# Logits of the last attention from fp32r parts in three products, and two token blocks made later

## What was changed

Queries and keys of the last attention are kept as two fp32r parts each. ScalarE writes the rounded part, and VectorE then subtracts it from the accumulator, writes the rest and frees the bank. The logits are three fp32r products instead of one fp32 product. The rests lie where the token blocks `t1` and `t2` were, so these blocks are made in the units `dz` 2, `dz` 3, `ga` 0 and `ga` 1 instead of `dq` 1 to `dk` 0. Two semaphores of the first block are merged into one.

```diff
-BY_DVE = ("gp", "gh", "pw", "az", "bz", "cz", "dz", "cx", "cb", "br", "w2", "bq")
+BY_DVE = ("gp", "gh", "pw", "az", "bz", "cz", "dz", "cx", "cb", "br", "w2", "bq", "dq", "dk")
...
-        fox_q, fox_k = at("fox_q", M, [P, 4, S]), at("fox_k", M + 8192, [P, 4, S])
+        fox_q_hi, fox_k_hi = at("fox_q_hi", M, [P, 4, S], f32r), at("fox_k_hi", M + 8192, [P, 4, S], f32r)
+        fox_q_lo, fox_k_lo = at("fox_q_lo", R_B, [P, 4, S], f32r), at("fox_k_lo", R_B + 8192, [P, 4, S], f32r)
...
-        x_squared, x0_made, x7_made = sem("x_squared"), sem("x0_made"), sem("x7_made")
+        x_squared, xT_ends_made = sem("x_squared"), sem("xT_ends_made")
...
                 if kind == "dq":
-                    copy_out(fox_q[:, j, :], r, freed["act"], scale=float(P) ** -0.5)
+                    copy_out(fox_q_hi[:, j, :], r, fox_hi_made, scale=float(P) ** -0.5)
                 if kind == "dk":
-                    copy_out(fox_k[:, j, :], r, freed["act"])
+                    copy_out(fox_k_hi[:, j, :], r, fox_hi_made)
...
-                if (kind, j) in (("dq", 2), ("dq", 3)):
-                    n = j - 1
+                if (kind, j) in (("dz", 3), ("ga", 0)):
+                    n = 1 if kind == "dz" else 2
                     act.wait_ge(t_step, T_STEP[n, "full"])
                     nc.scalar.activation(t_hi[n][:, :, :], t_full[n][:, :, :], ACT.Copy).then_inc(t_hi_made, 1)
...
-                if (kind, j) == ("dq", 1):
+                if (kind, j) == ("dz", 2):
                     dve.wait_ge(x2_saved, 16)
                     difference(full[1], rest[1], hi[0, 1], lo[0, 1], hi[0, 0], lo[0, 0])
-                if (kind, j) == ("dq", 2):
+                if (kind, j) == ("dz", 3):
                     dve.wait_ge(t_step, T_STEP[1, "full"])
...
-                if (kind, j) in (("dq", 3), ("dk", 0)):
-                    n = 1 if kind == "dq" else 2
+                if (kind, j) in (("ga", 0), ("ga", 1)):
+                    n = j + 1
                     dve.wait_ge(t_step, T_STEP[2, "full"])
                     dve.wait_ge(t_hi_made, n)
...
+                if kind == "dq":
+                    dve.wait_ge(fox_hi_made, j + 1)
+                    nc.vector.scalar_tensor_tensor(out=fox_q_lo[:, j, :], in0=acc[r % 4][:, :], scalar=float(P) ** -0.5,
+                                                   in1=fox_q_hi[:, j, :].bitcast(f32), op0=ALU.mult, op1=ALU.subtract)\
+                        .then_inc(freed["dve"], 1)
+                if kind == "dk":
+                    dve.wait_ge(fox_hi_made, j + 5)
+                    nc.vector.tensor_tensor(out=fox_k_lo[:, j, :], in0=acc[r % 4][:, :],
+                                            in1=fox_k_hi[:, j, :].bitcast(f32), op=ALU.subtract).then_inc(freed["dve"], 1)
...
-                    nc.tensor.matmul(ps[:, 0:w], fox_q[:, h, tok], fox_k[:, h, 0:w], start=True, stop=False)
+                    product(ps[:, 0:w], (fox_q_hi[:, h, tok], fox_q_lo[:, h, tok]),
+                            (fox_k_hi[:, h, 0:w], fox_k_lo[:, h, 0:w]), True, False)
```

More of the change, by code:

```diff
@@ L462, in program @@
         relu_used, sel_made = sem("relu_used"), sem("sel_made")
-        latq_parts = sem("latq_parts")
+        latq_parts, fox_hi_made = sem("latq_parts"), sem("fox_hi_made")
         latq_made, latq_copied = sem("latq_made"), sem("latq_copied")
@@ L690, in copy_xT @@
             def copy_xT(kt):
-                act.wait_ge(xT_made, kt) if kt < 7 else act.wait_ge(x7_made, 1)
+                act.wait_ge(xT_made, kt) if kt < 7 else act.wait_ge(xT_ends_made, 2)
                 nc.scalar.activation(hT_full[:, kt, :], (acc + side)[kt][:, :], ACT.Copy).then_inc(xT_copied, 1)
@@ L1566, in _ @@
             dve.wait_ge(scale_made, 1)
-            dve.wait_ge(x0_made, 1)
+            dve.wait_ge(xT_ends_made, 1)
             nc.vector.tensor_scalar(hT_full[:, 0, :], acc[0][:, :], scale_a[:, 0:1], mod[:, 0:1], ALU.mult, ALU.add)                .then_inc(h_full, 1)
@@ L2255, in _ @@
                     if t == TT - 1:
-                        ins.then_inc(xT_made if kt else x0_made, 1)
+                        ins.then_inc(xT_made if kt else xT_ends_made, 1)
             pe.wait_ge(scale_made, 1)
@@ L2260, in _ @@
                 ins = turn_tile(t, KT - 1)
-            ins.then_inc(x7_made, 1)
+            ins.then_inc(xT_ends_made, 1)
             for k, (kind, j) in enumerate(USED):
```

## The computation

```python
def forgetting_attention(q, k, v, f_logit, b_f):
    ...
    cum = jnp.cumsum(jax.nn.log_sigmoid((f_logit + b_f).astype(jnp.float32)), axis=1)
    ...
    def block(args):                       # one block of 128 queries
        ...
        logits = jnp.einsum('bqhd,bshd->bhqs', qb, kh).astype(jnp.float32) * (FOX_HEAD_DIM ** -0.5)
        logits = logits + jnp.transpose(cq, (0, 2, 1))[..., None] - cum_k[:, :, None, :]
        logits = jnp.where((key_pos[None, :] <= pos_q[:, None])[None, None], logits, -jnp.inf)
        p = jax.nn.softmax(logits, axis=-1).astype(vh.dtype)
        o = jnp.einsum('bhqs,bshd->bqhd', p, vh)
    ...

def hybrid_layer(x, ...):
    proj = h @ w_in                        # d_q, d_k, d_v, d_z and the gates are columns of it
    ...
    merged = jnp.sum(g * branch_d, axis=2) # g = sigmoid(gates), four branches
    return x + merged @ w_out
```

## Where the time went without the edit

| | |
|---|---|
| time, median of 3 runs | 1106.66 us (1106.61 to 1106.88) |
| the profiled execution | 1106.82 us, its span 1104.9 us |
| TensorE matmuls | 1096.4 us busy, 99% |
| TensorE weight loads (overlap the matmuls) | 928.7 us, 84% |
| VectorE | 748.9 us, 68% |
| ScalarE | 517.5 us, 47% |
| granted TensorE clock | 0.998 |

### Its profile

How to read it: one execution, slowest core, us unless ns; L and a number is a source line. 1 busy time by engine, 2 the same in 40 slices (tenths; PEclk the granted TensorE clock), 3 DMA queues, 4 the chain that set the end, 5 groups by cost and what they waited for, 6 DMA issues and landing times.

```text
span 1104.9 us, 17994 instructions
## 1 busy us (share of the span) xinstructions
PE 1096.4 (99%) x7298; PEld 928.7 (84%) x7298; DVE 748.9 (68%) x1202; ACT 517.5 (47%) x870; POOL 17.8 (2%) x40
## 2 busy tenths in 40 slices
PE   9999999999999999999999999999999999999997
PEld 8888888888888888878888887887789999999986
DVE  6876876954676247458789887447568777667853
ACT  7662354324675235544453535336544444444543
POOL 1000000000001001000000000000000000000000
PEclk9999999999999999999999999999999999999999
DMA  9543324422214422622222232231121322333241
GB/s 371 221 152 125 120 74 133 125 98 78 77 58 144 161 90 104 200 66 86 79 77 96 77 96 77 63 109 58 58 77 58 115 100 73 115 114 115 83 185 77
DMA packets 33618, 121.09 MB, mean 110 GB/s; under 512 B 3824, under 2 KB 3824, under 8 KB 33536
## 3 DMA queue, kind: packets, MB, share of 16 engines
q1 hardware_dynamic: 30672, 109.88, 29.2%
q0 software_dynamic: 2720, 10.03, 2.6%
q10 hardware_dynamic: 144, 0.03, 0.0%
HBM read 115.74 MB, written 4.19 MB: 109 GB/s over the span
## 4 chain that ended last, share of the span: by engine, by line
PE 98%; DMA 1%; ACT 0%; SPq 0%; DVE 0%; issue 0%
PE acc L1896 22%; PE acc L1898 22%; PE acc L1897 22%; PE acc L1908 2%; PE side L1908 2%; PE acc L1906 2%; PE side L1906 2%; PE acc L1904 2%; PE side L1904 2%; PE side L1896 2%; PE side L1897 2%; PE side L1898 2%; PE acc L2271 2%; PE side L2051 2%; PE side L2271 1%; PE side L2123 1%
## 5 line engine op out<-in xcount | busy, mean ns | idle before, releaser
L1201 DVE TENSOR_TENSOR w_lo<-raw,w_hi 128x1024 fp32r<-128x1024 f32 (+2 forms) x194 | 225.7, 1165 | 148.9 <-ACT w_hi L665 146.1
L1896 PE MATMUL acc<-hT_hi,w_hi 128*128 128x512 f32 x648 | 258.6, 399 | 0.0
L1898 PE MATMUL acc<-hT_hi,w_lo 128*128 128x512 f32 x648 | 252.8, 390 | 0.0
L1897 PE MATMUL acc<-hT_lo,w_hi 128*128 128x512 f32 x648 | 252.4, 389 | 0.0
L665 ACT ACTIVATE w_hi<-raw 128x1024 fp32r<-128x1024 f32 (+2 forms) x194 | 195.4, 1008 | 109.8 <-PE acc L1898 82.4
L1896 PEld LDWEIGHTS acc<-hT_hi,w_hi 128*128 128x128 f32 x648 | 121.8, 188 | 27.1 <-issue 2.4
L1898 PEld LDWEIGHTS acc<-hT_hi,w_lo 128*128 128x128 f32 x648 | 121.6, 188 | 26.0
L1897 PEld LDWEIGHTS acc<-hT_lo,w_hi 128*128 128x128 f32 x648 | 121.9, 188 | 23.6
L1896 PE MATMUL acc<-w_hi,hT_hi 128*128 128x512 f32 (+1 forms) x152 | 59.9, 394 | 0.0
L1898 PE MATMUL acc<-w_hi,hT_lo 128*128 128x512 f32 (+1 forms) x152 | 58.8, 387 | 0.0
L1897 PE MATMUL acc<-w_lo,hT_hi 128*128 128x512 f32 (+1 forms) x152 | 58.7, 386 | 0.0
(11 more groups left out here) (482 smaller groups left out, 2249.0 us busy)
## 6 DMA issues: line engine op xcount, KB each, us to landing
raw<-in_ga SPq DMA_DIRECT2D x32, 512.0 KB, 4.8
ada_raw<-in_ada SPq DMA_DIRECT2D x16, 512.0 KB, 11.5
raw<-in_wo SPq DMA_DIRECT2D x16, 512.0 KB, 3.5
raw<-in_br SPq DMA_DIRECT2D x16, 512.0 KB, 3.5
raw<-in_q SPq DMA_DIRECT2D x8, 512.0 KB, 3.5
raw<-in_u SPq DMA_DIRECT2D x8, 512.0 KB, 3.9
raw<-in_gp SPq DMA_DIRECT2D x8, 512.0 KB, 4.8
raw<-in_ada_w SPq DMA_DIRECT2D x8, 512.0 KB, 3.5
```

What stands on the lines that cost most here:

```text
L1201: nc.vector.tensor_tensor(out=lo[:, 0:width], in0=strip_of(k), in1=hi[:, 0:width].bitcast(f32), op=ALU.subtract).then_inc(lo_made, 1)
L1896: nc.tensor.matmul(ps, w[0], x[0], start=first, stop=False)
L1897: nc.tensor.matmul(ps, w[0], x[1], start=False, stop=False)
L1898: return nc.tensor.matmul(ps, w[1], x[0], start=False, stop=last)
```

## Forecast, written ahead of the run

TensorE was taken to bound the kernel, so only its own work counted: logit savings of about 1.5 us, nothing added for VectorE or ScalarE, gave 1105.3 us, range 1104.2 to 1106.6.

## Measured

About level: a run takes 0.27% more time than it did.

The changed kernel takes 1110.27 us (median of 9 runs, 1108.83 to 1110.40) against 1106.75 us of the kernel before in the same session (9 runs, 1106.58 to 1106.88). The ratio is 1.0027, 95% interval 1.0017 to 1.0038: slower, by 3.5 us in the median. The runs of the changed kernel lie in two groups, four of them from 1108.83 to 1108.99 and five from 1110.27 to 1110.40; the profiled execution, with a span of 1108.4 us, is of the upper group.

What follows compares the result with a forecast made beforehand.

Steps and rivals of the forecast that it cites:

- The step that failed: Around the gate units, 790 to 830 us: VectorE's 16 us idle in 40 should keep its added work off the path.
- late banks: Accumulator banks VectorE frees after ScalarE's copy: TensorE waiting about 4 us would give 1109; slower by over 0.2%: chance 0.06.
- the sum: Logits, four heads at each width: 4 x (0.18 + 0.125 + 0.07 + 0.015), about 1.5 us less.
- The logits: Three fp32r products replace each of sixteen fp32 products at widths 128 to 512: about 1.5 us less in all.
- The possible cost of loads at 128 columns: Logits at width 128: unhidden weight loads could cost some tenths of a us, leaving some 1.2 us of gain.
- The moved token blocks: Seven VectorE operations moved to the last gate panels and first merge units: wanted several units later, expected off the path.

## Looking back

### Why the prediction was wrong

The prediction was 1105.3 us with a range of 1104.2 to 1106.6, no change that counts; measured were 1110.27 us against 1106.75 before, slower by 0.27% (0.17% to 0.38%). The changed kernel has two values, near 1108.9 and near 1110.4 us, and both lie above the range.

**The main cause is one accumulator bank that comes free 2 us late.** The change makes VectorE free the banks of queries and keys. The last keys' bank is next wanted by the fourth token block of the first value unit, but VectorE and ScalarE are in the chain of the forget gates just then, from 707.05 to 715.85 us, and VectorE reads the bank only at 717.02. TensorE waits 1.99 us for it, 2.16 us by the starts. With that chain put one unit later, everything else of the change kept, the kernel took 1106.78 us against 1107.01 before (ratio 0.9998, 0.9989 to 1.0007). With VectorE freeing the key banks as the only edit of the kernel before, it took 1108.82 us, 1.81 more, and TensorE waited 1.43 us for this bank.

**The step that failed** is the sentence that none of VectorE's new work was expected on the path. It was argued from 16 us of idle time in 40 us around the gate units. The idle time was taken from the stretch of the moved token blocks, not from that of the new subtractions, and it was the wrong kind of number: VectorE has idle time in the key units too (6.83 us of 10 from 710 to 720 us are busy in the changed kernel, and 1.9 of the rest are waits inside the chain). What counts is what stands ahead of the one operation that frees a bank. The prediction did name late banks, beside other late work of VectorE, as a way to a slower kernel, at 1109 us, and gave all slower outcomes 0.06. That 1109 lies near the lower of the two measured values is luck: it was put at a wait of about 4 us less 1.5 us of gain, and the wait was 2.16 us and the gain 0.76. Before the change the ScalarE copy that freed this bank ended at about 715.40 and TensorE took it at 715.75: the margin was 0.35 us, and it could be read from the trace.

The Trainium skill says in "PSUM — Partial Sum Buffer", section "Engine vs sequencer instructions", that the queues of ScalarE and VectorE are strict FIFO. The trace agrees: the subtraction of the last keys, which began at 712.31 us with the chain put later, began at 717.02 behind the whole chain and a weight part.

**A cost that was in no term of the sum: the clock.** Behind the wait, products of 512 columns started 0.42 to 0.43 us apart instead of 0.23 for some 3.5 us, at 1.2 GHz; 1.60 us were lost there. Of these, 0.13 are lost even where the clock stays, in the kernel with five unused products in the wait (12.93 us from the bank to the first logits, 12.80 before the change), so the clock's part is 1.47 us. It comes in a part of the executions only, which fits the two values, 1.45 us apart: over a whole execution the mean granted clock is 0.9976 in the nine executions near 1110.4 us and 0.9986 in the ten near 1108.9, of which none was profiled. That the idle time brings it is borne out by filling it: with the five products in the wait, 0.86 us of idle time remained, the profiled execution kept a clock of 1.00 and reached the first logits 1.51 us earlier, though the bank came at the same moment, and the mean clock of its seven executions is 0.9989. A wait of 1.43 us, in the kernel where VectorE only copied the keys, lowered no clock in its profile, and none of its ten runs shows a second value. Neither filled kernel was faster as a whole (1109.76 us with five products, 1109.92 with nine): in the profiled executions a later transfer of the last weights took part of the gain back, and why it came later is open.

"TensorE: Matmul & The Clock Gate" of the Trainium skill, Part 1, "What's actually happening", says that the clock is throttled by default and that activity releases it, with two levels. The trace agrees with two levels (0.43 against 0.23 us).

**The logits were mis-sized.** 1.5 us of gain were expected, 0.76 came. At 128 columns an fp32r product was put at 0.065 us, by extrapolation from the wider ones; in the changed kernel such products start 0.11 to 0.12 us apart, like those of 256 columns:

```profile
738.72 0.31 PE L1906 MATMUL side<-fox_k_hi,fox_q_hi 128*128 128x128 f32 x1
738.86 0.28 PE L1907 MATMUL side<-fox_k_lo,fox_q_hi 128*128 128x128 f32 x1
738.98 0.28 PE L1908 MATMUL side<-fox_k_hi,fox_q_lo 128*128 128x128 f32 x1
739.09 0.27 PE L2191 MATMUL side<-forget_r,pick 128*128 128x128 f32 x1
...
781.11 0.48 PE L1906 MATMUL side<-fox_k_hi,fox_q_hi 128*128 128x512 f32 x1
781.43 0.40 PE L1907 MATMUL side<-fox_k_lo,fox_q_hi 128*128 128x512 f32 x1
781.66 0.39 PE L1908 MATMUL side<-fox_k_hi,fox_q_lo 128*128 128x512 f32 x1
```

One head's three products and bias product take 0.40 to 0.48 us (732.16 to 732.56, 738.72 to 739.20), where 0.26 were expected, and at this width the change costs 0.30 us in all instead of gaining 0.06. The possible cost of loads at 128 columns was named in the prediction, as some tenths of a us. At the wider ones the savings fell short by 0.13 to 0.17 us per width. There the second product starts 0.32 us after the first at 512 columns, not 0.23, so that one head takes 1.01 us (781.11 to 782.12) where 0.92 were expected. The first follows an fp32 product, which may account for it; in the kernel before, an fp32r product behind a bf16 one has such a step too (778.98 to 779.29), but no run took that apart.

**The moved token blocks were not quite free.** They were expected off the path. Alone they cost 0.68 us (1107.69 against 1107.01; the interval of the ratio, 0.9996 to 1.0015, includes none), by one wait of TensorE for the rest of a weight unit; in the changed kernel the same wait is 0.34 us, and 0.60 us are lost around it. With the blocks alone moved, VectorE comes to that unit 3.1 us later than before (845.19 against 842.08 us) while TensorE is on time up to there: two of the seven moved operations, the splits of the blocks at 817.92 and 822.19, stand ahead of it in its order.

The parts add up: a head start of 0.15 us at the first value product, the wait, the stretch behind it, the logits and the wait for the weights' rest are -0.15 + 2.16 + 1.60 - 0.76 + 0.60 = 3.45 us, and the span grew by 3.5, from 1104.9 to 1108.4. Without the 1.47 of the clock it is some 2.0, and the lower group of runs lies 2.2 us above the kernel before.

### What to carry to other kernels

When a change hands the freeing of a buffer to another engine, read on that engine's timeline what stands ahead of the freeing operation at the moment when the buffer is next wanted, and the margin that the old owner had; an idle share of the stretch says nothing about it. A chain that two engines hand to and fro can hold up both for its whole length, here 9 us; put it behind the operations that free buffers and not ahead of them. A wait of the engine that sets the time can cost more than its own length: here one of 2.0 us was followed in about half of the executions by a slower clock that cost 1.5 us more.

### What was not expected of the hardware

- A single idle time of 2.0 us of a TensorE that was busy before and after was followed by about 3.5 us at 1.2 GHz in 9 of 19 executions, if the upper group of times is read as those; both profiled ones, which are of that group, show it. Idle times of 0.86 and 1.43 us were not followed by one in their profiles.
- fp32r products of 128 columns started 0.11 to 0.12 us apart, those of 256 columns 0.12: below 256 columns nothing more was gained.
- Filling a wait of TensorE with unused work made the stretch behind it faster by 1.51 us in the profiled execution, though not the kernel: 1109.76 us against a median of 1108.98 for the changed kernel on the same chip.
